# A hybrid encoder layer on eight cores: GpSimd products emitted one slot later, and the memory heads' value matmuls at the end of their slots

## The chip, the cores and the metric

The program runs on all 8 cores of one Trainium2 chip, each core on 2048 of the 16384 rows (4 batches of 4096), with no exchange between cores. The metric is the device time in microseconds of the slowest core, the median of the runs.

## The reference

One layer, depth 1, model width 2048. What is computed, cut to what matters:

```python
h = rmsnorm(x, norm_gain[l])
proj = h @ w_in[l]                                   # (B,S,N_IN)
(q_a, k_a, v_a, z_a, u_b, v_b, z_b, q_c, z_c, gates) = jnp.split(proj, split_idx, axis=-1)
# branch A: 12 query heads of 128, window +-128, ALiBi, sink
o_a = windowed_gqa_sink(q_a, k_a, v_a, sink[l]) * jax.nn.silu(z_a)
# branch B: gMLP within chunks of 128 positions
o_b = chunked_spatial_gating(u_b, v_b, ...) * jax.nn.silu(z_b)
# branch C: 4 heads of 256 over 256 memory tokens
o_c = memory_cross_attention(q_c, rmsnorm(mem, ...), w_kv_mem[l]) * jax.nn.silu(z_c)
g_a, g_b, g_c = jnp.split(jax.nn.sigmoid(gates), N_BRANCH, axis=-1)
merged = (o_a @ w_br_a[l]) * g_a + (o_b @ w_br_b[l]) * g_b + (o_c @ w_br_c[l]) * g_c
x = x + merged @ w_out[l]
return rmsnorm(x, final_gain)
```

Both attentions are a softmax: exponentials of scores, a sum over the keys (in branch A plus the exponential of the sink), and a division by it. The kernel divides by multiplying with the inverse of the sum.

## The kernel before

Each core does its 2048 rows as two tiles (`tt` 0 and 1) of 1024. A tile goes through stages: keys and values, the silu gates z (written to `OT`), attention, the v and u parts of branch B, the merge, the output. Almost all work is matmuls of 128x128 weights with 512 columns. Weights come in chunks: each is 128x2048, loaded by GpSimd (`load_chunk`, L286) from `wall` as float32 into one of 8 slots of the ring `RG`, cast to bf16 on the way. A chunk's slot is freed when its last matmul has been written into the program, and then the load of the chunk 8 places on is put into GpSimd's queue, where it waits for that matmul. Every engine does its instructions in the order in which the program emits them.

The attention stage is written in 16 steps, called slots here: the 12 heads of branch A, then the 4 of branch C. In slot `i` the main list is the query projection of head `i` (8 pieces of four matmuls; 16 for a branch C head); in tile 0, slots 1 to 8 also hold 4 pieces for the memory keys and slots 9 and 10 hold 8 pieces for the memory values, which need 4 weight chunks each. `weave` spreads a side list evenly over the main list. The side list, made by `side`, holds

- the scores of head `i-1` (`a_sc`, 8 packs, or `c_sc`, 4), each in one of three PSUM banks, with VectorE's bias addition (L820, branch A) and ScalarE's exponential;
- of head `i-2`: `Sums.total` (ones matmuls, L854, that sum the exponentials, and ScalarE's copy of them to `RV`, L861 or L863), then `Sums.invert`, then the value matmuls, two halves in branch A (L933) and four steps in branch C (L1009), in three PSUM banks, the pool "pv", which the sums use as well;
- of head `i-3` (branch A) `fin`: VectorE's `gate` (L882), which multiplies the bank with what `rb` holds, into `OT`, and frees the bank.

`Sums.invert` is the round trip: VectorE's reciprocal (L868), then two DMAs on SyncE's queue, `inv<-RV` to DRAM and, when that has landed, `GN<-inv`, which spreads the row over 128 partitions into `rb` (1024 columns of `GN`). `Sums.scale` (L876) then multiplies `rb` with the gate z in `OT` on GpSimd, two instructions for a branch A head. Before the change they are emitted directly behind `invert`. In branch C `gate2` does that product on VectorE (L888) and the one with the bank in L890, for each of the four steps.

Branch A alternates two `rb` areas (`k * 4096`); branch C uses the first one for all its heads, and takes the other half of `GN` for the product of L888. After slot 15 the code goes on by hand, called the tail here: the first groups `v0` of branch B's v projection (4 pieces of four matmuls each), with the scores of head 15 and then the sums, inverses and values of heads 14 and 15 (`p14`, `p15`) woven in.

Of the kernel before, what the change touches and what calls it, by code (L numbers as in the profile page):

```python
# [10 lines left out]
F32 = mybir.dt.float32  # L11
# [172 lines left out]
def build_program():  # L184
# [26 lines left out]
    with ExitStack() as st:  # L211
        def sb(name, shape, dt):
            return st.enter_context(nc.sbuf_tensor(name, list(shape), dt))
# [6 lines left out]
        HX = sb("HX", [128, 4096], BF16)  # L220
# [3 lines left out]
        GN = sb("GN", [128, 2048], F32)  # L224
# [13 lines left out]
        def view(buf, off, cols, dt):  # L238
            if buf == "GN":
                return GN[:, off // 4: off // 4 + cols]  # L240
            nb = cols * (4 if dt == F32 else 2)
            v = BASE[buf][:, off // 2:(off + nb) // 2]
            return v.bitcast(F32) if dt == F32 else v

        def cel(buf, off, nbytes):
            return ["%s%d" % (buf, i) for i in range(off // 512, (off + nbytes + 511) // 512)]
# [5 lines left out]
        def psb(bank, n, off=0):  # L252
            return ps[:, bank * 512 + off: bank * 512 + off + n]

        def pc(b):
            return ["P%d" % b]
# [90 lines left out]
        def run(lst):  # L347
            for f in lst:
                f()

        def weave(main, side):
            n = len(main)
            k = 0
            for i, m in enumerate(main):
                m()
                t = (i + 1) * len(side) // n
                while k < t:
                    side[k]()
                    k += 1
            while k < len(side):  # L360
                side[k]()
                k += 1
# [467 lines left out]
        class Sums:  # L830
# [3 lines left out]
            def __init__(self, parts, cells, sink):  # L834
                self.parts, self.cells, self.sink = parts, cells, sink
                k = nhd[0] % 2
                nhd[0] += 1
                self.k = k
                self.r, self.rc = RV[:, k * 256:(k + 1) * 256], ["rv%d" % k]
                off = k * 4096 if sink is not None else 0  # L840
                self.rb, self.rbc = view("GN", off, 1024, F32), cel("GN", off, 4096)
                self.b = {}

# [40 lines left out]

            def gate2(self, s, dst, dstc, b, i):

                t, tc = view("GN", 4096 + i * 2048, 512, F32), cel("GN", 4096 + i * 2048, 2048)
                S.op("dve", lambda hh: hh.tensor_tensor(out=t, in0=self.rb[:, s * 512:(s + 1) * 512], in1=dst,  # L888
                                                        op=ALU.mult), r=self.rbc[4 * s:4 * s + 4] + dstc, w=tc)
                S.op("dve", lambda hh: hh.tensor_tensor(out=dst, in0=psb(b, 512), in1=t, op=ALU.mult),  # L890
                     r=tc, w=dstc + pc(b))

        def a_pv(tt, h):
            g = h // 3
            eoff = E_OFF[h % 2]
            Et = view("AR", eoff, 3072, BF16)

            def piece(j, qa, qb):
                e0 = EO[j] + (qa - QB0[j]) * 128
                n = (qb - qa + 1) * 128  # L900
                return Et[:, e0:e0 + n], n, cel("AR", eoff + e0 * 2, n * 2)
            qparts, qcells = [], []
            for q in range(4):
                lst = []
                for (j, qa, qb) in ((2 * q + 1, 2 * q + 1, 2 * q + 2), (2 * q + 2, 2 * q + 1, 2 * q + 2),
                                    (2 * q, 2 * q + 1, 2 * q + 1), (2 * q + 3, 2 * q + 2, 2 * q + 2)):
                    if tt == 0 and j == 0:
                        continue
                    eap, n, cl = piece(j, qa, qb)
                    lst.append((eap, (qa - 2 * q - 1) * 128, n))  # L910
                    qcells += cl
                qparts.append(lst)
            sm = Sums(qparts, qcells, c_es + h)

            def half(s):
                def f():
                    b = bank("pv")
                    parts, cells = [], []
                    for off in (1, 4, 0, 5, 2, 3):
                        j = 4 * s + off  # L920
                        if tt == 0 and j == 0:
                            continue
                        qa = max(QB0[j], 4 * s + 1)
                        qb = min(QB1[j], 4 * s + 4)
                        eap, n, cl = piece(j, qa, qb)
                        vap, vcl = vb_(tt, j)
                        parts.append((vap[:, g * 128:(g + 1) * 128], eap, (qa - 4 * s - 1) * 128, n))
                        cells += cl + vcl

                    def emit(hh):  # L930
                        ins = None
                        for i, (vap, eap, o, n) in enumerate(parts):
                            ins = hh.matmul(psb(b, n, o), lhsT=vap, rhs=eap, start=(i == 0), stop=True,  # L933
                                            skip_group_check=True)
                        return ins
                    S.op("pe", emit, r=sorted(set(cells)), w=pc(b))
                    sm.b[s] = b
                return f

            def fin(s):  # L940
                return lambda: sm.gate(s, *ot_slab(h, s))

            def inv():
                sm.invert()
                for s in range(2):
                    sm.scale(s, *ot_slab(h, s))
            return [sm.total, inv], [half(0), half(1)], [fin(0), fin(1)]

        def c_off(c):
            return ("HX", 0) if c % 2 == 0 else ("AR", Q_OFF)  # L950
# [415 lines left out]
        for tt in range(2):  # L1366
            kv_stage(tt)
            z_stage(tt)

            items = [("a", h) for h in range(12)] + [("c", c) for c in range(4)]  # L1370

            def side(i, tt=tt):
                sc, pv = [], []
                fin = late.pop() if late else []
                if 0 <= i - 1 < 16:
                    k, n = items[i - 1]
                    sc = a_sc(tt, n) if k == "a" else c_sc(tt, n)
                if 0 <= i - 2 < 16:
                    k, n = items[i - 2]
                    pv = (a_pv if k == "a" else c_pv)(tt, n)  # L1380
                    late.append(pv[2])
                if not pv:
                    return sc
                if len(sc) == 8:
                    return (sc[:3] + pv[0][:1] + sc[3:4] + pv[0][1:] + sc[4:5] + fin[:1] + sc[5:6] + fin[1:] +
                            pv[1][:1] + sc[6:] + pv[1][1:])
                return fin + pv[0][:1] + sc[:1] + pv[0][1:] + sc[1:] + pv[1]
            late = []
            for i in range(16):
                k, n = items[i]  # L1390
                main = a_q(tt, n) if k == "a" else c_q(tt, n)
                if tt == 0 and k == "a" and 1 <= n <= 10:
                    main = main + kv_mem(n - 1)
                weave(main, side(i))
            v0 = vb_groups(tt, 0)

            k, n = items[15]
            held = later(v0[0:4], "act")
            run(c_sc(tt, n))
            for a in held:  # L1400
                S.op(*a)
            p14, p15 = c_pv(tt, 2), c_pv(tt, 3)
            weave(v0[4:8], p14[0])
            run(v0[8:10])
            weave(v0[10:16], p14[1])
            run(p15[0])
            run(v0[16:20])
            weave(v0[20:24], p15[1])
            run(v0[24:])
            for k in range(1, 3):  # L1410
                run(vb_groups(tt, k))
            ln_stats()
            for g in range(12):
                weave(ub_groups(tt, g), spatial(g - 2) if g >= 2 else [])
            for cc in range(16):
                main = merge_cc(tt, cc, "bproj" if cc == 0 else "all")
                if cc == 0:
                    weave(main[:12], spatial(10) + spatial(11))
                    run(main[12:])
                else:  # L1420
                    run(main)
                if tt == 0:
                    if cc < 8:
                        next_stat(2 * cc)
                        next_stat(2 * cc + 1)
                    if cc == 9:
                        next_spread()
                    if cc == 10:
                        next_spread_mm()
            out_stage(tt)  # L1430
# [106 lines left out]
```

How the kernel before makes its waits and increments, by code:

```python
            def body(h):  # L120
                known = {}
                for rec in self.ops[e]:
                    need = {}
                    for (de, di) in rec["deps"]:
                        sem, val = self.ops[de][di]["sv"]
                        k = id(sem)
                        if known.get(k, 0) >= val:
                            continue
                        if k not in need or need[k][1] < val:
                            need[k] = (sem, val)
                    for k, (sem, val) in need.items():
                        h.wait_ge(sem, val)
                        known[k] = val
                    if rec["emit"] is None:
                        continue
                    ins = rec["emit"](h)
                    if rec["dma"]:
                        ins.then_inc(rec["sv"][0], 16)
                    elif rec["sig"]:
                        ins.then_inc(rec["sv"][0], 1)
```

## Time and profile before

| | |
|---|---|
| median of 3 runs | 2713.18 us (2711.8 to 2756.91) |
| the profiled execution, its own time | 2719.26 us |
| span of its slowest core, core 4 | 2717.7 us |
| spans of all cores | 2694.5 to 2717.7 us |
| TensorE matmuls busy | 2676.2 us (98%) |
| VectorE, ScalarE, GpSimd busy | 779.1, 593.9, 259.0 us |

The span is the time from a core's first to its last instruction; the time lies 1.6 us above that of the slowest core. A matmul's record ends later than the next one begins, so busy time of TensorE says that it had work, not how fast it went; how fast shows in the granted clock (1.00 is full speed, 0.50 half of it) and in the distance of its instructions.

### The profile page before, as it was taken

Reading aid. Unit: us, or ns where it says so; the run is one execution under the profiler, and the core shown is the slowest. Engines: PE = TensorE matmul, PEld = TensorE weight load, DVE = VectorE, ACT = ScalarE, POOL = GpSimd, SP = SyncE. Lnnn points to the kernel's source line nnn. Section 1 sums busy time; section 2 is a strip of 40 time slices with the busy share of each in tenths; the row PEclk is TensorE's granted clock in tenths of the full one; section 3 lists DMA queues with packets and bytes.
Section 4 is the critical chain, followed back from the end, with each engine's and each line's share of the span. In section 5 each row is a group of like instructions: output and inputs, shape, how many; then the busy total and the mean of one; then the engine's idle time right before and its main releaser. Section 6 shows DMA issues by size and latency. Waiting matters only on the chain.

```text
span 2717.7 us, 35403 instructions; the slowest of 8 cores (2694.5 to 2717.7 us)
## 1 busy us (share of the span) xinstructions
PE 2676.2 (98%) x13299; PEld 1249.1 (46%) x13299; DVE 779.1 (29%) x1301; ACT 593.9 (22%) x1165; POOL 259.0 (10%) x437
## 2 busy tenths in 40 slices
PE   8999999999999999999999999999999999999998
PEld 5444554434444444444444444544444444444444
DVE  7230054322622222211450001643163112112225
ACT  3221243233111111111121112533311111111012
POOL 1000122100000000000000000220000000000000
PEclk9999999999999999999999999999999999999999
DMA  9744667634455554444996444443544444444474
GB/s 218 161 78 78 106 129 131 121 68 87 74 103 102 109 109 78 71 75 89 273 220 120 76 77 78 96 101 68 95 71 74 75 77 76 74 77 77 78 201 155
DMA packets 82167, 287.05 MB, mean 106 GB/s; under 512 B 9168, under 2 KB 9552, under 8 KB 80720
## 3 DMA queue, kind: packets, MB, share of 16 engines
q0 software_dynamic: 55440, 201.74, 44.2%
q1 hardware_dynamic: 26560, 83.05, 9.9%
q8 instruction: 109, 1.79, 0.3%
q14 instruction: 58, 0.48, 0.1%
HBM read 469.57 MB, written 16.91 MB: 179 GB/s over the span
## 4 chain that ended last, share of the span: by engine, by line
PE 91%; DMA 6%; DVE 1%; issue 1%; ACT 0%; POOL 0%; SPq 0%; DVEq 0%; ACTq 0%; POOLq 0%
PE ps L336 88%; DMA GN<-inv 2%; DMA RG<-wall 2%; DMA inv<-RV 1%; PE ps L933 1%; PE ps L816 1%; DMA OT<-xs 1%; DVE RV L868 1%; PE ps L982 0%; PE ps L1113 0%; PE ps L1009 0%; PE ps L854 0%; POOL GN L876 0%; DVE GN L888 0%; DVE OT L890 0%
## 5 line engine op out<-in xcount | busy, mean ns | idle before, releaser
L336 PE MATMUL ps<-hT,RG 128*128 128x512 bf16 (+1 forms) x7296 | 1632.3, 379 | 1.9 <-ACT AR L1050 1.0
L336 PEld LDWEIGHTS ps<-hT,RG 128*128 128x128 bf16 x7296 | 710.5, 98 | 832.3 <-issue 5.5
L336 PE MATMUL ps<-OT,RG 128*128 128x512 bf16 x2048 | 458.3, 379 | 0.0
L286 POOL DMA_DIRECT2D RG<-wall x384 | 205.1, 535 | 2176.8 <-PE ps L336 1875.7
L1152 ACT ACTIVATE GN<-ps 128x512 f32<-128x512 f32 x192 | 114.3, 596 | 906.6 <-PE ps L336 906.6
L336 PEld LDWEIGHTS ps<-OT,RG 128*128 128x128 bf16 x2048 | 200.2, 98 | 240.7
L1160 DVE TENSOR_TENSOR GN<-ps,GN 128x512 f32<-128x512 f32 x128 | 88.6, 692 | 549.7 <-PE ps L336 528.3
L336 PE MATMUL ps<-RG,hT 128*128 128x512 bf16 x1008 | 226.2, 384 | 2.6 <-DMA RG<-wall 2.6
L336 PE MATMUL ps<-RG,AR 128*128 128x512 bf16 (+1 forms) x1072 | 228.4, 376 | 0.0
L820 DVE TENSOR_TENSOR ps<-ps,ND 128x384 f32<-128x384 f32 (+1 forms) x192 | 105.2, 554 | 385.6 <-PE ps L816 384.9
L336 PEld LDWEIGHTS ps<-RG,AR 128*128 128x128 bf16 x1072 | 104.9, 98 | 123.1
L336 PEld LDWEIGHTS ps<-RG,hT 128*128 128x128 bf16 x1008 | 99.2, 99 | 126.3 <-issue 12.1
L750 ACT ACTIVATE OT<-ps 128x512 bf16<-128x512 f32 x128 | 76.4, 597 | 343.9 <-PE ps L336 343.9
L1157 DVE TENSOR_TENSOR GN<-ps,GN 128x512 f32<-128x512 f32 x64 | 44.2, 691 | 293.9 <-PE ps L336 293.9
L823 ACT ACTIVATE AR<-ps 128x384 bf16<-128x384 f32 (+1 forms) x192 | 92.2, 484 | 156.1 <-DVE ps L820 154.0
L876 POOL TENSOR_TENSOR GN<-GN,OT 128x512 f32<-128x512 f32 x48 | 54.3, 1147 | 217.7 <-DMA GN<-inv 138.6
L1255 ACT ACTIVATE HX<-OT 128x512 bf16<-128x512 f32 (+1 forms) x65 | 40.5, 623 | 157.4 <-DVE OT L1254 145.6
L1125 DVE SCALAR_TENSOR_TENSOR AR<-ps,SM,CC 128x128 f32<-128x128 f32 x192 | 67.0, 349 | 15.9 <-DVE AR L1125 0.5
L1254 DVE TENSOR_TENSOR OT<-ps,OT 128x512 f32<-128x512 f32 (+1 forms) x65 | 43.9, 681 | 92.6 <-PE ps L336 79.1
L868 DVE RECIPROCAL RV<-RV 128x256 f32<-128x256 f32 x32 | 55.9, 1745 | 34.5 <-ACT RV L861 25.2
L1095 ACT ACTIVATE AR<-ps 128x512 bf16<-128x512 f32 x48 | 28.7, 597 | 136.6 <-PE ps L336 71.8
L1050 ACT ACTIVATE AR<-ps 128x512 bf16<-128x512 f32 x48 | 28.7, 597 | 106.9 <-PE ps L336 106.9
(125 smaller groups left out, 1062.7 us busy)
## 6 DMA issues: line engine op xcount, KB each, us to landing
RG<-wall POOLq DMA_DIRECT2D x384, 512.0 KB, 5.4
GN<-inv SPq DMA_DIRECT2D x32, 512.0 KB
OT<-xr SPq DMA_DIRECT2D x16, 1024.0 KB
y<-OT SPq DMA_DIRECT2D x30, 512.0 KB
OT<-xs SPq DMA_DIRECT2D x8, 1024.0 KB
HX<-xr SPq DMA_DIRECT2D x16, 512.0 KB
OT<-xt SPq DMA_DIRECT2D x16, 512.0 KB
OT<-xh SPq DMA_DIRECT2D x4, 512.0 KB
```

Of the source, the lines that this page charges most:

```text
L286: S.op("pool", lambda h: h.dma_start(out=RG[:, sl, :], in_=wall[row * 128:(row + 1) * 128, :]), r=list(gate), w=["R%d" % sl], dma=True)
L336: ins = h.matmul(psb(b, n), lhsT=pairs[i][0], rhs=pairs[i][1], start=(i == 0), stop=(i == N - 1))
L750: "act", lambda h: h.activation(out=dst, in_=psb(b, 512), func=AF.Silu), w=dc + pc(b))))
L820: S.op("dve", lambda hh: hh.tensor_tensor(out=psb(b, n), in0=psb(b, n), in1=ND[:, nd0:nd0 + n], op=ALU.add), r=["nd"], w=pc(b))
L823: S.op("act", lambda hh: hh.activation(out=Et[:, e0:e0 + n], in_=psb(b, n), func=AF.Exp, scale=slopes[h]), w=cel("AR", eoff + e0 * 2, n * ...
L868: S.op("dve", lambda hh: hh.reciprocal(out=r, in_=r), w=self.rc)
L876: S.op("pool", lambda hh: hh.tensor_tensor(out=t, in0=t, in1=src, op=ALU.mult), r=srcc, w=self.rbc[4 * s:4 * s + 4])
L1125: S.op("dve", lambda hh, q=q: hh.scalar_tensor_tensor(out=t1[:, q * 128:(q + 1) * 128], in0=psb(b, 128, q * 128), scalar=smc(c_lng + g), i ...
L1152: "act", lambda hh: hh.activation(out=gts[s], in_=psb(b, 512), func=AF.Sigmoid),
L1157: S.op("dve", lambda hh: hh.tensor_tensor(out=acs[s], in0=psb(b, 512), in1=gts[s], op=ALU.mult), r=gtc[s], w=acc[s] + pc(b))
L1160: S.op("dve", lambda hh: hh.tensor_tensor(out=gts[s], in0=psb(b, 512), in1=gts[s], op=ALU.mult), w=gtc[s] + pc(b))
L1254: S.op("dve", lambda hh: hh.tensor_tensor(out=x_, in0=psb(b, n), in1=x_, op=ALU.add), w=xc_ + pc(b))
```

## The change

It has three parts.

1. Branch A: `scale` moves out of the list that holds `invert` (slot `i`) to the front of the next slot's side list, where it is emitted with the head's `fin`, after the first main piece.
2. Branch C: in slots 13 to 15 six empty entries (`idle`) stand ahead of the value steps, so that these come at the slot's end. `rb` alternates in branch C as well, and the product of `gate2` goes to `HX` (bytes 4096 to 8191) instead of `GN`.
3. The tail: the sum of head 14 comes at once behind the scores; then four pieces; then head 14's inverse and head 15's sum and inverse, back to back; six pieces; then the values of 14 over six pieces, and those of 15 over eight.

```diff
@@ -837,7 +837,7 @@
-                off = k * 4096 if sink is not None else 0
+                off = k * 4096
                 self.rb, self.rbc = view("GN", off, 1024, F32), cel("GN", off, 4096)
@@ -884,7 +884,7 @@
-                t, tc = view("GN", 4096 + i * 2048, 512, F32), cel("GN", 4096 + i * 2048, 2048)
+                t, tc = view("HX", 4096 + i * 2048, 512, F32), cel("HX", 4096 + i * 2048, 2048)
@@ -940,11 +940,10 @@
-            def inv():
-                sm.invert()
+            def scales():
                 for s in range(2):
                     sm.scale(s, *ot_slab(h, s))
-            return [sm.total, inv], [half(0), half(1)], [fin(0), fin(1)]
+            return [sm.total, sm.invert], [half(0), half(1)], [scales, fin(0), fin(1)]
@@ -1382,9 +1381,12 @@
                 if len(sc) == 8:
-                    return (sc[:3] + pv[0][:1] + sc[3:4] + pv[0][1:] + sc[4:5] + fin[:1] + sc[5:6] + fin[1:] +
+                    return (fin[:1] + sc[:3] + pv[0][:1] + sc[3:4] + pv[0][1:] + sc[4:5] + fin[1:2] + sc[5:6] + fin[2:] +
                             pv[1][:1] + sc[6:] + pv[1][1:])
-                return fin + pv[0][:1] + sc[:1] + pv[0][1:] + sc[1:] + pv[1]
+                return fin[:1] + sc[:1] + pv[0][:1] + fin[1:] + sc[1:2] + pv[0][1:] + sc[2:] + [idle] * 6 + pv[1]
+
+            def idle():
+                pass
@@ -1400,13 +1402,13 @@
             p14, p15 = c_pv(tt, 2), c_pv(tt, 3)
-            weave(v0[4:8], p14[0])
-            run(v0[8:10])
-            weave(v0[10:16], p14[1])
-            run(p15[0])
-            run(v0[16:20])
-            weave(v0[20:24], p15[1])
-            run(v0[24:])
+            run(p14[0][:1])
+            run(v0[4:8])
+            run(p14[0][1:] + p15[0])
+            run(v0[8:14])
+            weave(v0[14:20], p14[1])
+            weave(v0[20:28], p15[1])
+            run(v0[28:])
```

GpSimd's queue, from its first load to the second head's products (L876 is `scale`, L286 a weight load):

```order
 L286 DMA RG<-wall 128x2048 x8
 L534 DMA WST<-wsT 128x1536
-L286 DMA RG<-wall 128x2048 x51
-L876 TENSOR_TENSOR GN<-GN,OT 128x512 x2
-L286 DMA RG<-wall 128x2048 x2
+L286 DMA RG<-wall 128x2048 x53
 L876 TENSOR_TENSOR GN<-GN,OT 128x512 x2
 L286 DMA RG<-wall 128x2048 x2
```

The first two products, and likewise all later ones, stand behind their slot's two loads instead of in front of them.

TensorE in slot 15 of tile 0, from the last score pair (L982 before, L981 after, since the file is one line shorter there) through the four value steps of head 13 (L1009, L1008); before:

```order
L982 MATMUL ps<-HX,KcT 128x512 x2
L336 MATMUL ps<-hT,RG 128x512 x8
L1009 MATMUL ps<-AR,Vc 128x512 x2
L336 MATMUL ps<-hT,RG 128x512 x4
L1009 MATMUL ps<-AR,Vc 128x512 x2
L336 MATMUL ps<-hT,RG 128x512 x8
L1009 MATMUL ps<-AR,Vc 128x512 x2
L336 MATMUL ps<-hT,RG 128x512 x4
L1009 MATMUL ps<-AR,Vc 128x512 x2
```

and now:

```order
L981 MATMUL ps<-HX,KcT 128x512 x2
L336 MATMUL ps<-hT,RG 128x512 x28
L1008 MATMUL ps<-AR,Vc 128x512 x2
L336 MATMUL ps<-hT,RG 128x512 x4
L1008 MATMUL ps<-AR,Vc 128x512 x2
L336 MATMUL ps<-hT,RG 128x512 x4
L1008 MATMUL ps<-AR,Vc 128x512 x2
L336 MATMUL ps<-hT,RG 128x512 x4
L1008 MATMUL ps<-AR,Vc 128x512 x2
```

The scores have moved ahead and the values are one piece apart at the end of the slot.

TensorE in the tail of tile 0, from head 14's sum (the first L854); before, up to head 15's sum:

```order
L854 MATMUL ps<-AR,ONES 32x256 x8
L336 MATMUL ps<-RG,hT 128x512 x24
L1009 MATMUL ps<-AR,Vc 128x512 x2
L336 MATMUL ps<-RG,hT 128x512 x4
L1009 MATMUL ps<-AR,Vc 128x512 x2
L336 MATMUL ps<-RG,hT 128x512 x8
L1009 MATMUL ps<-AR,Vc 128x512 x2
L336 MATMUL ps<-RG,hT 128x512 x4
L1009 MATMUL ps<-AR,Vc 128x512 x2
L854 MATMUL ps<-AR,ONES 32x256 x8
```

and now, up to head 14's last value step:

```order
L854 MATMUL ps<-AR,ONES 32x256 x8
L336 MATMUL ps<-RG,hT 128x512 x16
L854 MATMUL ps<-AR,ONES 32x256 x8
L336 MATMUL ps<-RG,hT 128x512 x32
L1008 MATMUL ps<-AR,Vc 128x512 x2
L336 MATMUL ps<-RG,hT 128x512 x4
L1008 MATMUL ps<-AR,Vc 128x512 x2
L336 MATMUL ps<-RG,hT 128x512 x8
L1008 MATMUL ps<-AR,Vc 128x512 x2
L336 MATMUL ps<-RG,hT 128x512 x4
L1008 MATMUL ps<-AR,Vc 128x512 x2
```

Head 15's sum now stands before head 14's values, and 48 matmuls lie between head 14's sum and its first value step, where 24 did.

## Rows read from the trace of the kernel before

**Rows 1.** The page: share of the span in which TensorE had matmuls.

```profile
PE 2676.2 (98%) x13299; PEld 1249.1 (46%) x13299; DVE 779.1 (29%) x1301; ACT 593.9 (22%) x1165; POOL 259.0 (10%) x437
```

**Rows 2.** Waits of TensorE, core 4: total us, times, longest.

```profile
PE ps L1009 <- DVE OT L890: 9.1, 4, 3.5
PE ps L933 <- DVE OT L882: 7.8, 6, 3.6
PE ps L336 <- DMA RG<-wall: 7.0, 5, 2.3
PE ps L854 <- DVE OT L890: 1.7, 2, 0.9
```

**Rows 3.** Two stretches with both tiles' attention, core 4: length, busy, PEclk, DMA.

```profile
345.00:620.00 275.00, 259.31 (x1476) 127.14 (x1475) 107.51 (x157) 99.73 (x224) 47.58 (x63) 0.97 0.55 107
1690.00:1930.00 240.00, 232.55 (x1351) 111.78 (x1350) 107.85 (x157) 98.79 (x218) 41.07 (x50) 0.99 0.42 87
```

**Rows 4.** TensorE in order of time: start, us, what, [idle before, releaser].

```profile
421.50 0.76 PE L933 MATMUL ps<-AR 128*128 128x256 bf16 x5 [1.26 <-DVE OT L882]
...
449.04 1.89 PE L336 MATMUL ps<-RG,HX 128*128 128x512 bf16 x8
453.26 1.02 PE L336 MATMUL ps<-RG,HX 128*128 128x512 bf16 x4 [2.33 <-DMA RG<-wall]
456.55 3.57 PE L336 MATMUL ps<-RG,HX 128*128 128x512 bf16 x8 [2.11 <-DMA RG<-wall]
...
491.17 0.76 PE L933 MATMUL ps<-AR 128*128 128x256 bf16 x5 [3.57 <-DVE OT L882]
...
584.20 1.01 PE L1009 MATMUL ps<-AR,Vc 128*128 128x512 bf16 x2 [3.50 <-DVE OT L890]
...
1715.18 0.27 PE L933 MATMUL ps<-AR,KEEPV 128*128 128x256 bf16 x1 [1.33 <-DVE OT L882]
...
1891.28 0.82 PE L1009 MATMUL ps<-AR,Vc 128*128 128x512 bf16 x2 [3.54 <-DVE OT L890]
```

**Rows 5.** GpSimd in order of time, slots 9 to 11 of tile 0.

```profile
446.25 2.71 POOL L286 DMA_DIRECT2D RG<-wall  x5
465.31 2.26 POOL L876 TENSOR_TENSOR GN<-GN,OT 128x512 f32<-128x512 f32 x2 [16.34 <-ACT Vc L371]
467.52 2.72 POOL L286 DMA_DIRECT2D RG<-wall  x5
```

**Rows 6.** The chain that ended last: start, us, what. Four round trips.

```profile
405.33 1.75 DVE RV L868
...
419.42 1.16 POOL GN L876
...
469.27 1.75 DVE RV L868
471.09 6.14 DMA inv<-RV
477.31 11.64 DMA GN<-inv
489.09 1.15 POOL GN L876
...
559.53 1.76 DVE RV L868
...
563.04 4.12 DMA GN<-inv
567.25 0.70 DVE GN L888
...
1700.59 1.75 DVE RV L868
...
1713.10 1.15 POOL GN L876
```

**Rows 7.** The core with the shortest span.

```profile
core 7: 2694.5 us, clock 0.998
```

## The prediction

> **What bounds the kernel now.** The page comes first: TensorE has matmuls for 98% of the span [rows 1], and the change removes none. So all that it can win is idle time of TensorE and time at the lower clock. The list of TensorE's waits tells what ends its idle time. On core 4, the slowest, there are 9.1 us for the values of branch C and 1.7 us for its sums, both ended by VectorE's L890; 7.8 us for the values of branch A, ended by L882; 7.0 us for weights [rows 2]. Then the windows: in tile 0's attention and tail TensorE is busy for 259.31 of 275 us, in tile 1's for 232.55 of 240, so 15.7 + 7.5 = 23.1 us are idle, and the granted clock there is 0.97 and 0.99 [rows 3]. Last, TensorE in order of time puts the waits at their places [rows 4].
>
> The clock's share is a term of its own. At 449.04 eight matmuls take 1.89 us; behind the two waits for weights the same eight take 3.57 us [rows 4], the distance of the lower of the two levels, 1.2 GHz instead of 2.4. By the means, (1 - 0.97) x 275 = 8 us of full-speed work are lost in tile 0 and 0.01 x 240 = 2 us in tile 1 [rows 3]. So 23 + 10 = 33 us are the most that the change can give back: 1.2% of the time. A measurement of this kernel tells about 2%, 54 us, from no change. "Within 2%" is therefore nearly certain before any detail is read; the rest is about where inside it the time lands.
>
> **Part 1, the products behind the loads.** Before, GpSimd reaches `scale` in the middle of a slot and waits until `GN<-inv` has landed; the loads of that slot stand behind it although their ring slots are free. The two products of slot 10 start at 465.31 after 16.34 us of idle time, and only then do five loads go out together at 467.52; a slot earlier five go at 446.25 [rows 5]. TensorE pays for that twice.
>
> (a) Weights come late. TensorE waits 2.33 us and 2.11 us for chunks of the memory values (inputs `RG` and `HX`) at 453.26 and 456.55 [rows 4]: 4.4 of the 7.0 us. The third and fourth chunks of slot 10 are loads of the burst at 446.25. Their ring slots come free at the middle and the end of slot 9; slot 10 has eight query pieces and a few side entries, some 8 us, ahead of the value matmuls at 449.04 [rows 4], so slot 9 ends at about 441, 5 us before 446.25, and its middle lies 8 us further back. Issued there, 5 to 13 us earlier, both have landed: -4.4 us. The other 2.6 us are in the first key and value stage and stay.
>
> (b) The burst collides with the round trip. Every load shares the DMA engines with `inv<-RV` and `GN<-inv`. The trip of 469.27, 1.8 us behind five loads, takes 6.14 us for the small write and 11.64 us for the spread, 19.8 us from reciprocal to product; TensorE then waits 3.57 us at 491.17, since its "pv" bank is freed only by `gate` [rows 4, 6]. An undisturbed spread takes 4.12 us [rows 6]. From these pairs come the deadlines: product start less reciprocal start, less the wait. In tile 0's slots with key pieces, 419.42 - 405.33 - 1.26 = 12.8 us; around slots 11 and 12, 19.8 - 3.6 = 16.2 us; in tile 1, 1713.10 - 1700.59 - 1.33 = 11.2 us [rows 4, 6].
>
> The change keeps these deadlines: `invert` and both gates stay at the same main piece of their slots, by counting both side lists, and the product's new place, behind the next slot's first piece, is earlier than any landing seen, since the reciprocal comes half a slot before the slot's end and the trip takes over 9 us. The one thing that it changes for the trip is when loads are issued beside it. In tile 1 the only load now goes at the slot's end, about 5 us after the reciprocal, when the small write is through or nearly so: undisturbed, reciprocal and write take 563.04 - 559.53 = 3.5 us [rows 6]. The spread beside one load has no row; between 4.1 us alone and 11.6 us behind five I take up to 7, near the lower end. 3.5 + 7 = 10.5 us, under 11.2. In tile 0 the query's load is freed about 2 us behind the reciprocal, just with the small write, and the key chunk's load 3.5 us later, just with the spread. Bounds: 3.5 + 4.1 = 7.6 us if neither disturbs, and 14.1 us as at 405.33, with two loads between, if both do [rows 6]. I take 10 to 12 us, as one load at a time is nearer to the lower end than two together: under 12.8, with little to spare. In slot 11 the burst has four loads and starts some 8 us earlier, so the trip sees its end only; 12 to 16 us against 16.2.
>
> The 7.8 us for L882 so go almost wholly: -7.8, with 0 to +3 us that stays as small waits in tile 0; I take +1. GpSimd's own 259.0 us of work [rows 1] cost nothing, before or after.
>
> What the Trainium skill says of it, in DMA: Bandwidth & Descriptors, section Queues, rings and completion order: a DMA engine serves its queues in turn, one packet of each. By that a 4 KB write should never wait for a whole weight load, and the trip would stay near its lower end; the trace's 6.14 us for the write behind five loads, against 563.04 - 559.53 - 1.76 = 1.75 us for it alone, speaks for less fairness than the rule has. By the rule alone the +1 above would be 0.
>
> **Part 2, branch C in slots 13 to 15.** Before, TensorE waits for nothing in these slots: all of the 9.1 + 1.7 us for L890 are behind slot 15. The values move from four places in the last third to the last four pieces. What is moved onto the end: each step takes VectorE 0.70 us in L888 [rows 6] and about as much in L890, which has the same shape, 1.4 us, against about 1.3 us of TensorE per piece and step, so the gates keep up to 0.4 us over four steps; the next user of a bank comes two pieces later. Cost 0. `rb` of its own for every second head lets the spread go before the previous head's gates are done, which is also worth 0 here, where nothing waits, but is needed for part 3. If the cover were gone (spread landing later than 9 us after the reciprocal), a wait of at most 2 us would show in each of six slots.
>
> **Part 3, the tail.** Before, head 14's reciprocal starts at 559.53, its spread is issued at 563.04 and takes 4.12 us to 567.2 [rows 6], while TensorE gets to the fourth value step about that time, with three banks full; it waits there, again at head 15's sum, and at head 15's fourth step 3.50 us (584.20) and in tile 1 3.54 us (1891.28) [rows 4], as head 15's reciprocal stands behind head 14's four gates. Now twelve more four-matmul distances count: a piece is 0.86 us (half of the 1.89 us for eight, less the overlap of records). From the inverse to head 14's first value are six pieces, to the fourth twelve pieces and three steps, 10.4 + 1.3 = 11.7 us, against a trip of 7.6 us [rows 6] and one gate. Head 15's trip starts directly behind: at worst 3 + 7 us later than head 14's, 17 us, while its fourth value, which needs the first gate, comes after twenty pieces and seven steps, 20 us. Both are covered: -10.8 us (9.1 + 1.7), all of the line L890 [rows 2].
>
> **Clock.** If the waits go, so do their slow stretches: -8 and -2 us. One costs about 3.57 - 1.89 = 1.7 us [rows 4], so that is five in tile 0 and one in tile 1, for some ten waits: only the longer ones bring one.
>
> **Sum.** 4.4 + 7.8 - 1 + 10.8 + 10 = 32 us off core 4's span: 2717.7 - 32 = 2685.7, or 2687 with the 1.6 us around it. The profiled execution lies 6 us over the median of the runs. I do not take these 6 us off again: they are themselves such waits, which differ from core to core and run to run (core 7, with fewer, has 2694.5 us [rows 7]), and the time without them should be the same in both. Core 7 cross-checks: its own L890 and L882 waits and two slow stretches, about 14 us, taken off give 2680, so all cores should come to lie at 2680 to 2687. Forecast **2687 us**, 1.0% under 2713.2.
>
> **Rivals.**
> - Loads beside every trip in tile 0: the trips become as at 405.33, 14.1 against 12.8 us, in each of eight slots, and some bring a slow stretch of 1.7 us: 8 x 1.3 + 2 x 1.7 = 14 us. 2701 us. For it: the issue times worked out above meet exactly these two DMAs. Against it: one load at a time. 12%.
> - Only the tail wins: branch A's waits come from the DMA engines' load and not from the queue, and stay. 10.8 us and three slow stretches of 1.7 us: 16 us off. 2703 us. For it: the same weights pass the same DMA engines, whatever their order. 8%.
> - Nothing comes of it: the waits reappear at the next dependency. 2713 us. 3%.
> - Slower than before: loads issued at their own time meet the spread in every slot of both tiles, and the trip exceeds its deadline by 1.5 us in all 20; from one wait each and a slow stretch at every second: 20 x 1.5 + 10 x 1.7 = 47 us against the 32 won. 2728 us. It decides from a trip of 12.7 us in tile 1, and one of 12.5 was seen there (1713.10 - 1700.59 [rows 6]). 2%.
> - The forecast, 2682 to 2694: 75%.
>
> **Range and chances.** 2681 to 2703 takes in the forecast, its bounds and most of the first two rivals. Faster by over 2% would need 54 us where 33 are to be had: 1%. Slower by over 2%: 1%. Within: 98%.
>
> **What would show it.** In the changed kernel's profile: no wait of L1008 or L854 for L890 (part 3); `RG<-wall` waits only before 150 us (a); GpSimd's loads one or two at a time right behind the matmul that frees the slot, waits for L882 under 3 us (b); PEclk 1.00 in both stretches. Wrong would be: waits for L882 in every slot of tile 0; a new wait for L888's `HX`; core spans that stay spread over 20 us.

## The result and the profile after

The changed kernel takes 2701.3 us (median of 8 runs) beside 2714.78 us for the kernel before: ratio 0.9951, 95% interval 0.9941 to 0.9961, or 13 us faster. I had forecast 2687 us, 26 us under the median then shown, and 2701.3 lies inside the range of 2681 to 2703; but the gain is only about half of the forecast one. (Medians below can hold executions in which one die ran at a lower clock; the ratios leave these out.)

The page after, its span line and the line that answers to [rows 1]:

```profile
span 2699.3 us, 35399 instructions; the slowest of 8 cores (2689.1 to 2699.3 us)
PE 2671.0 (99%) x13299; PEld 1248.5 (46%) x13299; DVE 778.6 (29%) x1301; ACT 593.9 (22%) x1165; POOL 260.3 (10%) x437
```

The cores lie closer together than before, 10 us instead of 23, and the slowest is now core 5. Of its waits of TensorE, these answer to [rows 2] (total us, times, longest):

```profile
PE ps L933 <- DVE OT L882: 9.5, 11, 3.7
PE ps L336 <- DMA RG<-wall: 2.6, 1, 2.6
```

All waits for L890 are gone, on this core and the seven others; the one for weights is in the first key and value stage, at 58.58. The waits for L882 are not: 9.5 us in 11 waits, where core 4 had 7.8 us in 6. The same stretches as in [rows 3], on core 5:

```profile
345.00:620.00 275.00, 270.85 (x1568) 134.37 (x1566) 108.07 (x159) 107.02 (x243) 49.53 (x65) 0.99 0.59 116
1690.00:1930.00 240.00, 235.20 (x1344) 111.88 (x1342) 97.71 (x143) 99.22 (x223) 38.86 (x47) 1.00 0.43 89
```

Tile 0's idle time fell from 15.7 to 4.2 us. Tile 1's, 4.8 us, is of another kind. TensorE in order of time (start, us, what, idle before and releaser):

```profile
469.89 1.33 PE L933 MATMUL ps<-AR 128*128 128x256 bf16 x5 [3.69 <-DVE OT L882]
...
1689.54 0.27 PE L933 MATMUL ps<-AR,KEEPV 128*128 128x256 bf16 x1 [0.60 <-DVE OT L882]
1700.37 0.27 PE L933 MATMUL ps<-AR,KEEPV 128*128 128x256 bf16 x1 [0.60 <-DVE OT L882]
...
1706.04 0.51 PE L854 MATMUL ps<-AR,ONES 128*32 128x256 bf16 x16
...
1711.20 0.27 PE L933 MATMUL ps<-AR,KEEPV 128*128 128x256 bf16 x1 [0.60 <-DVE OT L882]
```

Nine slots of tile 1 have this wait, always 0.60 us, every 10.83 us. A wait that repeats like this points to the fixed order of the instructions and not to the DMA engines' load; the next rows show where. VectorE ahead of the wait at 1711.20, and GpSimd's products:

```profile
1707.79 0.57 DVE L820 TENSOR_TENSOR ps<-ps,ND 128x384 f32<-128x384 f32 x1 [1.01 <-PE ps L816]
1708.27 1.74 DVE L868 RECIPROCAL RV<-RV 128x256 f32<-128x256 f32 x1
1709.93 0.54 DVE L820 TENSOR_TENSOR ps<-ps,ND 128x384 f32<-128x384 f32 x1
1710.38 0.68 DVE L882 TENSOR_TENSOR OT<-ps,GN 128x512 bf16<-128x512 f32 x1
```

```profile
1704.82 2.26 POOL L876 TENSOR_TENSOR GN<-GN,OT 128x512 f32<-128x512 f32 x2 [1.47 <-DMA GN<-inv]
```

The products were done at 1707.1, 3.3 us before the gate. So the gate did not wait for its data: it stood in VectorE's queue behind a bias addition that itself had to wait for its scores, the reciprocal, and one more addition.

The single long wait, at 469.89 in slot 11 of tile 0, is the other kind. The bank is freed by the gate of head 8, whose round trip began in slot 10. VectorE's reciprocals for heads 8 and 9, then SyncE and GpSimd ahead of the wait:

```profile
448.97 1.74 DVE L868 RECIPROCAL RV<-RV 128x256 f32<-128x256 f32 x1
...
463.86 1.74 DVE L868 RECIPROCAL RV<-RV 128x256 f32<-128x256 f32 x1
```

```profile
450.80 0.50 SPq L377 DMA_DIRECT2D inv<-RV  x1
457.26 0.31 SPq L377 DMA_DIRECT2D GN<-inv  x1
```

```profile
452.26 2.26 POOL L876 TENSOR_TENSOR GN<-GN,OT 128x512 f32<-128x512 f32 x2 [10.65 <-DMA GN<-inv]
454.47 1.12 POOL L286 DMA_DIRECT2D RG<-wall  x2
456.57 0.53 POOL L286 DMA_DIRECT2D RG<-wall  x1 [0.98 <-PE ps L816]
457.60 0.53 POOL L286 DMA_DIRECT2D RG<-wall  x1 [0.50 <-PE ps L816]
458.63 0.53 POOL L286 DMA_DIRECT2D RG<-wall  x1 [0.50 <-issue]
467.80 2.26 POOL L876 TENSOR_TENSOR GN<-GN,OT 128x512 f32<-128x512 f32 x2 [8.65 <-DMA GN<-inv]
...
475.70 2.26 POOL L876 TENSOR_TENSOR GN<-GN,OT 128x512 f32<-128x512 f32 x2 [1.26 <-DMA GN<-inv]
```

From the issue of head 8's write to that of its spread it took 6.5 us, and from there to the product 10.5 us, with five loads issued from 454.47 to 458.63; the product waited for the spread to the end. When the write was issued, none of the five was out, but the DMA engines were 79% or more busy in every window of 2 to 4 us from 440 to 472, at first with the five loads issued in slot 9, from 432.99 to 441.09. Two of the five still went out together, behind a product (452.26) on which GpSimd had waited 10.65 us. Two explanations were to be told apart: that the side list's order makes the small waits (A), or that the loads, now issued at their own time beside every round trip, do (B).

### The profile page after: what moved, and what is told of

Read it like the earlier page. It is cut to its first block, busy times and chain, and to the rows that moved or that the text cites. A ratio compares the mean times of both kernels' runs of the same rounds, so it can differ in the third digit from the quotient of the medians.

```text
span 2699.3 us, 35399 instructions; the slowest of 8 cores (2689.1 to 2699.3 us)
## 1 busy us (share of the span) xinstructions
PE 2671.0 (99%) x13299; PEld 1248.5 (46%) x13299; DVE 778.6 (29%) x1301; ACT 593.9 (22%) x1165; POOL 260.3 (10%) x437
## 4 chain that ended last, share of the span: by engine, by line
PE 96%; DMA 3%; DVE 1%; issue 0%; SPq 0%; ACT 0%; POOL 0%; DVEq 0%; ACTq 0%; POOLq 0%
PE ps L336 92%; PE ps L933 1%; PE ps L816 1%; DMA RG<-wall 1%; DMA OT<-xs 1%; PE ps L981 1%; PE ps L1008 1%; PE ps L854 0%; PE ps L1112 0%; DMA GN<-inv 0%; DMA inv<-RV 0%; DVE OT L882 0%; DVE ps L820 0%; SPq L377 0%; DVE OT L1266 0%
## 5 line engine op out<-in xcount | busy, mean ns | idle before, releaser
L286 POOL DMA_DIRECT2D RG<-wall x384 | 205.2, 535 | 2307.8 <-PE ps L336 1881.0
L876 POOL TENSOR_TENSOR GN<-GN,OT 128x512 f32<-128x512 f32 x48 | 54.3, 1148 | 67.3 <-DMA GN<-inv 50.2
L1094 ACT ACTIVATE AR<-ps 128x512 bf16<-128x512 f32 x48 | 28.7, 597 | 136.5 <-PE ps L336 83.9
L816 PE MATMUL ps<-AR 128*128 128x384 bf16 (+1 forms) x168 | 53.4, 320 | 0.0
```

The costliest lines, as they stand in the source:

```text
L286: S.op("pool", lambda h: h.dma_start(out=RG[:, sl, :], in_=wall[row * 128:(row + 1) * 128, :]), r=list(gate), w=["R%d" % sl], dma=True)
L816: ins = hh.matmul(psb(b, n_, o_), lhsT=kap, rhs=qap, start=(i == 0), stop=True, skip_group_check=True)
L876: S.op("pool", lambda hh: hh.tensor_tensor(out=t, in0=t, in1=src, op=ALU.mult), r=srcc, w=self.rbc[4 * s:4 * s + 4])
```

## The experiments

**1. The tail alone.** `tail_only` is the kernel before with

```
-                off = k * 4096 if sink is not None else 0
+                off = k * 4096
-                t, tc = view("GN", 4096 + i * 2048, 512, F32), ...
+                t, tc = view("HX", 4096 + i * 2048, 512, F32), ...
```

and the seven new lines of the tail. Expected:

> The kernel before with part 3 alone (the tail's new order, with the second area for every second head of branch C and the product in HX, which it needs). The tail's waits for L890 cost about 11 us on core 4 and some 5 us of clock. If they were the whole of what the change won net, this kernel alone gives the ratio of the full change, 0.995 (about 13 us), and parts 1 and 2 give nothing net. If part 1 won too, this kernel wins less than the full change: 8 us, 0.997. Both theories: no wait of the value steps for L890; branch A's waits and the weights' waits as before.

Measured: 2701.77 us, ratio 0.9955 (0.9943 to 0.9967). The tail alone wins what the whole change wins. The slowest core, core 7, has the same kinds of waits for gates and weights as the kernel before, here in slots 5, 10 and 12:

```profile
385.81 1.33 PE L933 MATMUL ps<-AR 128*128 128x256 bf16 x5 [2.12 <-DVE OT L882]
...
455.02 1.02 PE L336 MATMUL ps<-RG,HX 128*128 128x512 bf16 x4 [2.71 <-DMA RG<-wall]
458.08 3.27 PE L336 MATMUL ps<-RG,HX 128*128 128x512 bf16 x8 [1.87 <-DMA RG<-wall]
...
491.37 1.11 PE L933 MATMUL ps<-AR 128*128 128x256 bf16 x5 [3.20 <-DVE OT L882]
```

The tail itself has no wait left. Two cores of eight have one of 1.5 and 2.7 us for L890 in slot 14, against the expectation; the kernel before has one too, on core 0:

```profile
522.18 0.59 PE L1009 MATMUL ps<-AR,Vc 128*128 128x512 bf16 x2 [3.36 <-DVE OT L890]
```

**2. The products alone.** `scale_only` is the kernel before with `scales` as the first entry of `fin` and of the side list, and nothing else. Expected:

> The kernel before with part 1 alone (scale at the front of the next slot's side list). Theory A (the additional list entry shifts the fourth and fifth score pack by one piece, and reciprocal and gate stand behind their bias additions on VectorE): nine or ten waits of 0.6 us for L882 in tile 1, one of some 3 to 4 us in slot 11 of tile 0, no wait for weights of the memory values; net against before 0 to 5 us won, ratio 0.998 to 1.0. Theory B (the loads beside the round trip make it late in tile 1): the same waits, but there the product on GpSimd ends just ahead of the gate. In the changed kernel it ended 3 us ahead, so A is favoured.

Measured: 2716.43 us, ratio 1.0009 (1.0000 to 1.0018), just above the expected 0.998 to 1.0. Part 1 as written is worth nothing or a loss. Its small waits are those of the changed kernel (core 4):

```profile
1696.95 0.27 PE L933 MATMUL ps<-AR,KEEPV 128*128 128x256 bf16 x1 [0.60 <-DVE OT L882]
1707.78 0.27 PE L933 MATMUL ps<-AR,KEEPV 128*128 128x256 bf16 x1 [0.60 <-DVE OT L882]
```

GpSimd's products for the second of them were done at 1703.8, 3.2 us ahead of the gate at 1706.95, which speaks against theory B:

```profile
1701.52 2.27 POOL L876 TENSOR_TENSOR GN<-GN,OT 128x512 f32<-128x512 f32 x2 [1.60 <-DMA GN<-inv]
```

**3. The products without an entry.** `folded` is the changed kernel with

```
+                if fin:
+                    s0, f0 = sc[0], fin.pop(0)
+                    sc = [lambda: (f0(), s0())] + sc[1:]
```

in `side` and the old order of entries behind it. Expected:

> The changed kernel, but scale is called within the first score entry of the side list and takes no entry of its own, so that TensorE's and VectorE's order in branch A is that of the kernel before. Theory A: the waits of 0.6 us in tile 1 are gone, the period of its slots falls from 10.83 to 10.07 us, about 7 us less in all: 2694 us, ratio 0.9925; the wait in slot 11 of tile 0 stays, perhaps 0.8 us shorter. Theory B: the waits stay, ratio 0.995.

Measured: 2693.74 us, ratio 0.9924 (0.9910 to 0.9937), 7 us under the changed kernel, and no wait in tile 1 on any core. TensorE's first halves there, 10.07 us apart, with a sum between them, and VectorE's reciprocal for that sum:

```profile
1695.10 0.51 PE L854 MATMUL ps<-AR,ONES 128*32 128x256 bf16 x16
...
1699.50 0.27 PE L933 MATMUL ps<-AR,KEEPV 128*128 128x256 bf16 x1
...
1709.57 0.27 PE L933 MATMUL ps<-AR,KEEPV 128*128 128x256 bf16 x1
```

```profile
1696.46 1.74 DVE L868 RECIPROCAL RV<-RV 128x256 f32<-128x256 f32 x1
```

GpSimd does its products and loads in the same order as in the changed kernel; what differs is at which piece the scores stand on TensorE, and so when their additions on VectorE can start. For the small waits theory A holds, B falls. The wait in slot 11 stays on seven of eight cores, 5.36 us on the slowest (core 0):

```profile
471.20 1.33 PE L933 MATMUL ps<-AR 128*128 128x256 bf16 x5 [5.36 <-DVE OT L882]
```

**4. The entry without the products.** `entry_only` is the kernel before with `([idle] if fin else []) +` ahead of `sc[:3]`. Expected:

> The kernel before with one empty entry at the front of the side list of branch A slots and nothing else: scale stays behind invert, the tail is the old one. Theory A (the shift by one entry is what costs in tile 1): eight or nine waits of 0.6 us for L882 in tile 1 appear here as well, on top of the old ones; 5 to 8 us slower than before, ratio 1.002 to 1.003. Theory B (loads beside the round trip): the order of loads and products on GpSimd is the old one, so nothing new appears, ratio 1.000.

Measured: 2720.84 us, ratio 1.0020 (1.0011 to 1.0030). An entry that does nothing costs 5 us, by the same waits. By the mean of the eight cores, TensorE's idle time between 1690 and 1930 rises from 6.5 to 11 us; between 345 and 620 it is 11.4 before and 12.2 here, though single waits are distributed otherwise (one of 8.6 us for weights on core 0). Core 1:

```profile
1701.95 0.27 PE L933 MATMUL ps<-AR,KEEPV 128*128 128x256 bf16 x1 [0.60 <-DVE OT L882]
1712.78 0.27 PE L933 MATMUL ps<-AR,KEEPV 128*128 128x256 bf16 x1 [0.60 <-DVE OT L882]
```

**5. The sum two entries earlier.** `early_sum` is `folded` with

```
-   return (sc[:3] + pv[0][:1] + sc[3:4] + pv[0][1:] + sc[4:5] + fin[:1] + ...
+   return (sc[:1] + pv[0][:1] + sc[1:2] + pv[0][1:] + sc[2:5] + fin[:1] + ...
```

Expected:

> As folded, and in branch A slots the sum comes after the first score pack and the inverse after the second (before: third and fourth), so the round trip starts some 2 us earlier. If the wait in slot 11 is the trip's lateness (18.8 us for head 8 against about 15 allowed), it shrinks from 3.7 to about 1.5 us and may lose its slow stretch of the clock: 4 to 6 us less than folded, 2689 us, ratio 0.9905. If it is bandwidth alone (the trip ends when the burst of five loads ends, whenever it starts), it stays, and the time is that of folded.

It was run once more beside experiment 9. Expected:

> The kernel called early_sum again, beside kvv_early on the same chip, for the comparison: ratio 0.991 to the kernel before as in the first run, within its interval of 0.9897 to 0.9927.

Measured: 2691.24 us, ratio 0.9912 (0.9897 to 0.9927), and the second time 0.9898 (0.9883 to 0.9913). The wait in slot 11 has shrunk to 1 us or less: in the first profile three of eight cores have it, the longest on core 7, the others none, and the clock drops there on none; some cores have one of 1.0 to 2.4 us earlier in tile 0. Core 7:

```profile
465.07 0.76 PE L933 MATMUL ps<-AR 128*128 128x256 bf16 x5 [0.98 <-DVE OT L882]
```

No kernel that does the whole work is clearly faster. Against `folded` the gain is 0.1% to 0.3%, and the two intervals of the first runs overlap.

**6. A lighter burst.** `light_burst` is `folded` with 512 of 2048 columns in the five loads issued in slot 10. Expected:

> The kernel called folded, with the five weight loads that are issued in slot 10 of tile 0 cut to 512 of their 2048 columns, so three quarters of each of these loads are left out. If the wait in slot 11 (2.9 to 5.8 us) comes from head 8's spread sharing the DMA engines with this burst, the spread takes 4 to 6 us instead of over 10 and the wait is gone with its slow stretch: 5 to 7 us less than folded. If it comes from the queues (GpSimd, VectorE), it stays.

Measured: 2687.72 us, ratio 0.9900 (0.9887 to 0.9913), 6 us under `folded`, whose interval it just touches. SyncE and GpSimd for head 8:

```profile
450.39 0.50 SPq L378 DMA_DIRECT2D inv<-RV  x1
455.45 0.32 SPq L378 DMA_DIRECT2D GN<-inv  x1
```

```profile
461.70 2.27 POOL L877 TENSOR_TENSOR GN<-GN,OT 128x512 f32<-128x512 f32 x2 [2.70 <-DMA GN<-inv]
```

The spread takes 6 us instead of 10.5 to 12, the wait in slot 11 is gone on all cores, and so is the slow stretch behind it. Without the bulk of the five loads the wait does not occur. They are not all of the trip's length: the write, issued ahead of all five, still takes 5.1 us here, where it takes about 1.75 alone.

**7. Without the empty entries.** `no_idle` is `folded` without `[idle] * 6`. Expected:

> The kernel called folded without the six empty entries ahead of branch C's value steps (part 2 without its position). If part 2 is worth nothing, as predicted, 2693.7 us, ratio 0.9925, and no wait of the value steps. The kernel with the tail alone showed on two of eight cores one wait of 1.5 to 2.7 us for L890 in slot 14 of tile 0; if these cores are not chance, they return here and the time is 1 to 3 us higher, ratio 0.993.

Measured: 2695.3 us, ratio 0.9922 (0.9908 to 0.9935), no wait for L890 on any core. Part 2's position shows no gain beside part 1. The same numbers price part 1 without its shift: `no_idle` against `tail_only`, 0.9922 against 0.9955, is 0.33%, 9 us. (The two also differ in the order of the other entries in branch C's slots, which was not tested alone.)

**8. Early sum with the products in their old place.** `unmoved` is `early_sum` with `scale` behind `invert`. Expected:

> The kernel called early_sum with scale left directly behind invert, as before the change: the early sum, part 2 and the new tail without part 1. It tells what part 1 is worth once the trips start earlier. If the products block the loads enough to matter: waits for weights of the memory values in slot 10 again and bursts of five, 3 to 7 us above early_sum's 2691 us, ratio 0.993 to 0.994. If the earlier trip makes the queue's order indifferent: ratio 0.991.

Measured: ratio 0.9924 (0.9908 to 0.9940). Its interval overlaps that of `early_sum`'s first run and lies almost wholly above that of the second; between the two theories it leans to the first, with some 3 us for the products' place once the trips start earlier, less than the 9 us above. Of cores 0 to 3 in its profile, three have a wait of about 2 us for L890 in slot 14 (the first row, core 0), and two wait for weights of the memory values again, as in the kernel before (the second row, core 2):

```profile
517.01 0.59 PE L1009 MATMUL ps<-AR,Vc 128*128 128x512 bf16 x2 [1.84 <-DVE OT L890]
```

```profile
454.31 1.89 PE L336 MATMUL ps<-RG,HX 128*128 128x512 bf16 x8 [2.34 <-DMA RG<-wall]
```

**9. The burst elsewhere.** `kvv_early` is `early_sum` with `kv[KVO[h - 1]]` and `KVO = [0, 1, 8, 9, 2, 3, 4, 5, 6, 7]`. Expected:

> The kernel called early_sum with the memory value chunks (four loads each) moved from slots 9 and 10 of tile 0 to slots 3 and 4, the memory keys behind them; all work is done. If the burst hurts because the slot behind it (11) has only 8 pieces, the two bursts now stand before slots of 12 pieces and their waits go: 1 to 4 us less than early_sum run beside it, ratio 0.990. If any slot behind a burst suffers, the same time as early_sum.

Measured: 2690.57 us, ratio 0.9907 (0.9892 to 0.9922), no better than `early_sum`. The wait moved along: slot 5, behind the two bursts, has a wait of 2.2 to 4.0 us for the gate on every core, on core 3 at 408.00. So it is not only the short slot 11 that suffers behind such a burst.

```profile
408.00 1.33 PE L934 MATMUL ps<-AR 128*128 128x256 bf16 x5 [3.94 <-DVE OT L883]
```

## Why the prediction was wrong

**The tail (part 3) was right.** -10.8 us of waits and the clock behind them were foretold; all waits for L890 are gone in the changed kernel, and the tail alone gives 0.45%, 12 us. It is less than the 10.8 + 5 us that three slow stretches would make. Core 4's waits for L890 are no exception, as the eight cores of that profile have 6.9 to 13.1 us of them, 10 in the mean; so it may be the share of the clock that was taken too high, which no run shows by itself.

**Weights late (a) was right on its own.** The waits for `RG` with `HX` are gone in the changed kernel, and back in `unmoved`. But the step took their 4.4 us, and their slow stretches, as a gain beside the rest. They had been covering another wait. In the kernel before, head 8's trip in slot 10 was nearly as long as now; its reciprocal and the next half of TensorE there:

```profile
447.89 1.74 DVE L868 RECIPROCAL RV<-RV 128x256 f32<-128x256 f32 x1
```

```profile
472.30 0.76 PE L933 MATMUL ps<-AR 128*128 128x256 bf16 x5
```

(The first is head 8's reciprocal, the second the half in slot 11 that needs its gate.) The product started at 465.31 [rows 5], 17.4 us behind the reciprocal, and TensorE came to the half only at 472.30, having waited for weights and run slowly in between. Now the reciprocal is at 448.97, the product at 467.80, and TensorE is there at 466.2 and waits 3.69 us. So most of those gains came back as one wait and a slow stretch. That this wait follows from the removed ones is read from these times; that the burst makes the trip late enough for a wait was shown by experiment 6.

**The step that failed in tile 1:** "The change keeps these deadlines: `invert` and both gates stay at the same main piece of their slots, by counting both side lists". The count was true and the conclusion was not. The fourth score pack moved from behind the third main piece to behind the fourth, where `invert` is, and the fifth from the fourth to the fifth, where the first gate is. Each has a bias addition, and the two stand on VectorE ahead of the reciprocal and of the gate, as they did before. What changed is when the first of them can start: the fourth pack's scores now come a piece behind the sum instead of right behind it, and the reciprocal has to wait for their addition. It starts 1708.27 - 1706.04 = 2.2 us behind the sum's first matmul, where it was 1.4 us in the kernel before and in `folded` (1696.46 - 1695.10). TensorE's sum in the kernel before, for the reciprocal at 1700.59 [rows 6]:

```profile
1699.22 0.51 PE L854 MATMUL ps<-AR,ONES 128*32 128x256 bf16 x16
```

I had looked at when the data of the gate are ready (the trip) and not at what is queued in front of it. Price: 10.83 - 10.07 = 0.76 us in each of nine slots, 7 us, shown twice: `folded` wins 7 us, `entry_only` loses 5. The cost of the shift was no term of the sum at all; the forecast had put it at nothing because the pieces were the same.

**The step that failed in tile 0:** the trips were weighed for the slots with key pieces and, with "12 to 16 us against 16.2", for slot 11. Both came out: on core 5 the trips of the slots with key pieces took 9.9 to 10.9 us from reciprocal to product, and head 9's, begun in slot 11, 475.70 - 463.86 = 11.8 us, without a wait. Head 8's, begun in slot 10 beside the memory values' loads, had no deadline and no term. It took 467.80 - 448.97 = 18.8 us, and what was allowed was 18.8 - 3.69 = 15.1 us, as the gate comes in slot 11, which has only 8 pieces. Before, the burst at 467.52 [rows 5] stood behind head 8's own product and met head 9's trip; issued from 454.47 on, it meets head 8's spread. (I had four loads some 8 us earlier; it was five, the first of them 13 us earlier.) I had seen that it leaves the one trip and not that it enters the other. It costs 3.7 us and, in lost work at the lower clock, 1.7 to 3.4 us on the slowest cores.

Together with the 7 us of tile 1 these are 12 to 14 us, and 14 us lie between the forecast and the measurement.

**The rivals.** Apart from head 7's trip, begun in slot 9, whose gate was up to 0.6 us late on two cores, the other trips of tile 0 met their deadlines, and those of tile 1 by 3 us. So rival one (loads beside every trip) was wrong as a mechanism, though its 2701 us was the time. Rival two (only the tail wins) has the net right, as `tail_only` equals the whole change, but not the reason: branch A's waits did not stay, they were exchanged for others.

**Part 2** was taken as 0, and no gain of its position shows. "Before, TensorE waits for nothing in these slots" holds for core 4 only: core 0 waited 3.36 us in slot 14 (522.18 above). Such waits are there on some cores in the kernel before, `tail_only`, `entry_only` and `unmoved`, 0.4 to 3.4 us; with the products moved there are two in `scale_only`, of 0.5 and 1.1 us, and none in the changed kernel, `folded` and `no_idle`. **The 33 us** as the most to be had are not contradicted: `light_burst`, with nearly no wait left but a part of five loads left out, gains 27 us and reaches 2687.7 us, the time that I had forecast for this change.

The spread's 10.5 us among five loads and 6 us with a quarter of their bytes show that such loads delay the round trip. From the rule that a DMA engine serves its queues in turn (the Trainium skill, DMA: Bandwidth & Descriptors, section Queues, rings and completion order) I had concluded that the trip would stay near its lower end; the 6.5 and 10.5 us of this case's trace do not agree with that conclusion. Whether the engines took turns and the share was too small, or did not, no run shows; the spread moves 0.5 MB itself, so the conclusion was weak for it from the start.

## What to carry to other kernels

When work is woven by a list spread over another list, a new entry can move those around it to other places, on every engine that they use; a no-op entry cost 0.2% here. Compare, for each engine, what stands ahead of the instruction that frees a bank, not only at which piece it is emitted, and add such a step to an entry that is there.

A wait that is removed has stretched the time in which something else came in. Before its time is booked as a gain, ask which transfer lands during it, and by how much that would be late. And where transfers are issued earlier, ask which round trip they will now meet, not only which one they leave.

## What was not expected of the hardware

A 4 KB write to DRAM and the spread of it took 1.75 and 4.1 us alone [rows 6], and 6.5 and 10.5 us while the DMA engines worked on the 0.5 MB weight loads from another engine's queue. With five of those loads cut to a quarter the spread took 6 us, and the write still 5.1 us.

Of the waits of TensorE seen here, those of 0.6 us each every 10.8 us never lowered the granted clock; the single one of 3.69 us on core 5 was followed by a stretch at 1.2 GHz, as two windows of core 5 show (length, busy time of each engine, granted clock, DMA share, GB/s):

```profile
470.00:474.00 4.00, 4.00 (x16) 2.04 (x15) 1.75 (x4) 1.58 (x3) 0.21 (x2) 0.50 1.04 243
...
478.00:482.00 4.00, 4.00 (x34) 1.86 (x32) 1.46 (x3) 2.38 (x5) 0.00 (x0) 1.00 0.10 19
```

TensorE is busy throughout in both; it gets 16 matmuls done in the first and 34 in the second, not all of one shape.
